# Query products in four 396-column slabs, values turned from a doubled copy, and another order of units in the recurrent mixer

**Profiler page.** One profiled execution on the slowest core, in us unless ns is written; L12 is line 12 of the kernel. 1 busy time (PEld: TensorE's weight loads), 2 busy tenths in 40 slices (PEclk: granted clock), 3 DMA queues, 4 the chain that ended last, 5 costly groups with the idle time before them and its releaser, 6 DMA issues.

```text
span 1163.3 us, 15706 instructions
## 1 busy us (share of the span) xinstructions
PE 1105.2 (95%) x6382; PEld 959.2 (82%) x6382; DVE 710.7 (61%) x939; ACT 571.6 (49%) x819; POOL 29.2 (3%) x42
## 2 busy tenths in 40 slices
PE   5998799999999999998999999999999897999996
PEld 5997588888888789777888888897899786999995
DVE  5768765544558764765565564575566677555555
ACT  6687664443447452554554354454455334444441
POOL 0110010000000000000100000000000000000000
PEclk9999899999999998998999999999999898999998
DMA  9444446556545665000485655554434454556530
GB/s 296 135 126 149 144 152 221 186 174 217 181 145 154 182 199 179 1 1 21 145 263 176 217 181 174 189 182 151 138 115 140 145 182 143 186 177 207 168 132 37
DMA packets 128487, 183.52 MB, mean 158 GB/s; under 512 B 8688, under 2 KB 101040, under 8 KB 128288
## 3 DMA queue, kind: packets, MB, share of 16 engines
q1 hardware_dynamic: 126896, 178.08, 47.0%
q0 software_dynamic: 1232, 4.08, 1.1%
q10 hardware_dynamic: 288, 0.36, 0.1%
HBM read 181.45 MB, written 1.05 MB: 157 GB/s over the span
## 4 chain that ended last, share of the span: by engine, by line
PE 87%; DVE 7%; ACT 3%; issue 2%; DMA 1%; POOL 0%; POOLq 0%; SPq 0%; DVEq 0%; ACTq 0%
PE bank L537 82%; PE bank L540 5%; DVE wlo L1693 1%; ACT whi L1200 1%; DVE xres L1699 1%; DMA raw<-in_a_w_in 1%; ACT L1189 1%; DVE rr L1874 1%; DVE ii L1693 0%; ACT work L1189 0%; DVE bn L2470 0%; ACT xc L1189 0%; DVE work L1693 0%; POOL rstd L485 0%; DVE o L1693 0%
## 5 line engine op out<-in xcount | busy, mean ns | idle before, releaser
L1693 DVE TENSOR_TENSOR wlo<-raw,whi 128x2048 fp32r<-128x2048 f32 (+2 forms) x173 | 391.7, 2269 | 166.3 <-ACT whi L1200 165.2
L1200 ACT CAST whi<-raw 128x2048 fp32r<-128x2048 f32 (+2 forms) x173 | 326.3, 1892 | 88.1 <-PE bank L537 87.6
L537 PE MATMUL bank<-xth,whi 128*128 128x256 f32 x704 | 203.4, 289 | 1.2 <-issue 0.8
L537 PE MATMUL bank<-whi,xth 128*128 128x512 f32 (+1 forms) x512 | 201.3, 397 | 1.8 <-DVE xtl L1693 1.8
L537 PE MATMUL bank<-xtl,whi 128*128 128x256 f32 x704 | 201.4, 286 | 0.0
L537 PE MATMUL bank<-xth,wlo 128*128 128x256 f32 x704 | 201.3, 286 | 0.0
L537 PE MATMUL bank<-wlo,xth 128*128 128x512 f32 (+1 forms) x512 | 197.0, 389 | 0.0
L537 PEld LDWEIGHTS bank<-xth,whi 128*128 128x128 f32 x704 | 137.3, 195 | 3.5 <-issue 2.8
L537 PE MATMUL bank<-whi,xtl 128*128 128x512 f32 (+1 forms) x512 | 138.6, 389 | 0.0
L537 PEld LDWEIGHTS bank<-xtl,whi 128*128 128x128 f32 x704 | 137.3, 195 | 0.6
L537 PEld LDWEIGHTS bank<-xth,wlo 128*128 128x128 f32 x704 | 137.0, 195 | 0.0
(11 more groups left out here) (250 smaller groups left out, 1284.7 us busy)
## 6 DMA issues: line engine op xcount, KB each, us to landing
raw<-in_ffn_w_gu SPq DMA_DIRECT2D x88, 512.0 KB, 5.1
raw<-in_w_ff SPq DMA_DIRECT2D x32, 1024.0 KB, 5.2
raw<-in_ffn_w_down SPq DMA_DIRECT2D x22, 1024.0 KB, 5.0
raw<-in_w_in SPq DMA_DIRECT2D x20, 1024.0 KB, 5.1
raw<-in_a_w_in SPq DMA_DIRECT2D x12, 1024.0 KB, 7.8
raw<-in_a_w_out SPq DMA_DIRECT2D x6, 1024.0 KB, 5.0
raw<-in_kv_w SPq DMA_DIRECT2D x6, 1024.0 KB, 5.3
raw<-in_b_w_q SPq DMA_DIRECT2D x6, 1024.0 KB, 6.3
```

The costliest lines, as they stand in the source:

```text
L537: return pe.matmul(out_, lhs, rhs, start=start, stop=stop, skip_group_check=True)
L1200: act.copy(whi[u % N_SPLIT][0:np_, 0:n], raw[u % N_RAW][0:np_, 0:n]).then_inc(sig["rounded"], 1)
L1693: return dve.tensor_tensor(out_, x, y, op)
```

**Starting point.**

| what | value |
|---|---|
| time, median of 3 | 1165.23 us |
| the profiled execution: time, span | 1165.14 us, 1163.3 us |
| busy: PE, DVE, ACT | 1105.2 us (95%), 710.7 us (61%), 571.6 us (49%) |
| mean matmul of 512 columns, of 256 columns | 389 ns, 286 ns |
| 75 to 90 us: PE, DVE, ACT busy of 15.00; PE clock | 15.00, 8.81, 14.88; 1.00 |
| 90 to 100 us: PE, DVE, ACT busy of 10.00; PE clock | 5.93, 9.93, 9.93; 1.00 |
| 100 to 110 us: PE, DVE, ACT busy of 10.00; PE clock | 8.97, 8.79, 6.81; 0.83 |
| 130 to 137.4 us: PE, DVE, ACT busy of 7.40; PE clock | 1.37, 6.56, 1.49; 0.83 |
| 137.4 to 152 us: PE, DVE, ACT busy of 14.60; PE clock | 14.57, 9.38, 6.99; 0.85 |
| 383.2 to 393.7 us: PE, DVE, ACT busy of 10.50; PE clock | 8.65, 9.10, 5.22; 1.00 |
| 451 to 466.2 us: PE, DVE, ACT busy of 15.20; PE clock | 14.36, 6.33, 3.46; 0.77 |

**Computes.**

```python
# mixer: x and y are halves of one product; r, i are gates of the convolved x
xc = conv4(h @ w_in_x) + conv_b
r, i = sigmoid(xc @ w_ra + b_ra), sigmoid(xc @ w_ix + b_ix)    # block-diagonal
s = scan(exp(-8 * softplus(-lam) * r), sqrt(1 - a*a) * i * xc) # a: the decay just named
h = h + (gelu(h @ w_in_y) * s) @ w_out
# attention: queries and branch gates come from one matrix
qg = hn @ w_q                       # 16 heads x 96 columns, then 48 gate columns
q, gates = qg[:, :1536], sigmoid(qg[:, 1536:] + bias)
kc, vc = mlp_k(blocks(k_cmp)), mlp_v(blocks(v_cmp))   # 15 compressed blocks per group
o = g0 * attend(q, kc, vc) + g1 * attend(rope(q), ks, vs) + g2 * attend(rope(q), kw, vw)
```

**Modification.** In the mixer the order of units changes, so that all x units come before the last two gate groups and two y units come last; each recurrence, GELU and product becomes a step of its own between the splits of two units (ScalarE and VectorE). The bank of the unit `y4` is chosen apart. In the attention the query matrix with its gate columns is four slabs of 396 columns and no unit of its own for the gates; the values of the compressor are doubled by GpSimd into a copy and turned by one transposition in place of a transposition and a product with the identity; the hidden layer of the compressed values is laid out four times, so that one product fills all four row groups in place of four products. Slab numbers after the first attention shift by one.

```diff
+QW = (H1 * DQK + 3 * H1) // 4
-        order0 = [("x", 0), ("x", 1), ("y", 0), ("x", 2), ("y", 1), ("x", 3), ("y", 2), ("g", 0), ("g", 1),
-                  ("x", 4), ("y", 3), ("x", 5), ("y", 4), ("g", 2), ("g", 3), ("y", 5)]
+        order0 = [("x", 0), ("x", 1), ("y", 0), ("x", 2), ("g", 0), ("x", 3), ("y", 1), ("g", 1), ("x", 4),
+                  ("x", 5), ("y", 2), ("g", 2), ("y", 3), ("g", 3), ("y", 4), ("y", 5)]
...
-            add_w(("q", c // 2, c % 2), rows(a["b_w_q"][0], 4 * (c % 2), 4, 512 * (c // 2), 512))
-        add_w(("gates1",), rows(a["b_w_q"][0], 0, KD, H1 * DQK, 3 * H1))
+            add_w(("q", c // 2, c % 2), rows(a["b_w_q"][0], 4 * (c % 2), 4, QW * (c // 2), QW))
...
+            pool.wait_ge(sig["slab_act"], 2)
+            pool.wait_ge(sig["slab_dve"], 2)
+            for t in range(NT):
+                pool.tensor_copy(v_twice[:, t, :].rearrange("p (g r v) -> p g r v", g=G1, r=2),
+                                 kv[:, t, G1 * DQK:G1 * (DQK + DV)].rearrange("p (g v) -> p g v", g=G1)[:, :, None, :]
+                                 .to_broadcast([P, G1, 2, DV])).then_inc(sig["v_twice"], 1)
...
-                            src = kv[:, t, off + (g + j) * dh:off + (g + j + 1) * dh]
-                            at = lambda r0: banks[bk][r0:r0 + dh, S * j + P * t:S * j + P * (t + 1)]
-                            m = tr(at(0), src)
                             if twice:
-                                m = mm(at(dh), src, ident, True, True)
+                                src = v_twice[:, t, n_out * (g + j):n_out * (g + j + 1)]
+                            m = tr(banks[bk][0:n_out, S * j + P * t:S * j + P * (t + 1)], src)
...
-            hi, lo = take(("gates1",))
...
-            for p4 in range(4):
-                ps_ = slice(32 * p4, 32 * p4 + NC)
-                for g in range(G1):
-                    for h_ in range(2):
-                        m = mm(banks[2][ps_, DV * g:DV * (g + 1)], hidT[:, 1, h_, NC * g:NC * (g + 1)], w2v[:, h_, :],
-                               h_ == 0, h_ == 1)
-                m.then_inc(sig["vc_made"], 1)
+            for g in range(G1):
+                for h_ in range(2):
+                    m = mm(banks[2][:, DV * g:DV * (g + 1)], hidT4[:, h_, g, :, :].rearrange("p r c -> p (r c)"),
+                           w2v[:, h_, :], h_ == 0, h_ == 1)
+            m.then_inc(sig["vc_made"], 1)
+            q_unit()
             scores_c(1, (2, 3))
...
+            gate_group(1)
+            input_pair(4)
+            recurrence_exp(1)
+            input_pair(5)
+            take_and_finish(("y", 2))
+            recurrence_scan(0)
+            recurrence_scan(1)
+            gelu(2)
+            gate_group(2)
+            split_ahead(("y", 3))
+            recurrence_exp(2)
+            product(0)
+            gelu(3)
+            gate_group(3)
+            product(1)
+            split_ahead(("y", 4))
+            recurrence_exp(3)
+            product(2)
+            split_ahead(("y", 5))
+            recurrence_scan(2)
+            recurrence_scan(3)
+            gelu(4)
+            gelu(5)
```

More of the change, by code:

```diff
@@ L180, in build @@
         kv = sb("kv", [P, NT, KV], F32, ph)
-        q = sb("q", [P, NT, H1 * DQK], F32, ph)
+        q = sb("q", [P, NT, 4 * QW], F32, ph)
         gb = sb("gb", [P, 3 * H1], F32, ph)
@@ L194, in build @@
         x2l = sb("x2l", [P, KD, S], F32R, q2)
-        bkh = sb("bkh", [DQK, CB, G1 * NC], F32R, q2)
-        bkl = sb("bkl", [DQK, CB, G1 * NC], F32R, q2)
+        q3 = ExitStack()
+        bkh = sb("bkh", [DQK, CB, G1 * NC], F32R, q3)
+        bkl = sb("bkl", [DQK, CB, G1 * NC], F32R, q3)
+        q3.close()
+        hidT4 = sb("hidT4", [P, 2, G1, 4, 32], F32, q2)
         q2.close()
@@ L291, in build @@
         cmp_w += [rows(a["cmp_w1_v"], k0, 8, 0, CH) for k0 in (0, 8)]
-        for c, src in enumerate(cmp_w):
-            add_w(("hid", c), src)
-            add_w(("q", c // 2, c % 2), rows(a["b_w_q"][0], 4 * (c % 2), 4, 512 * (c // 2), 512))
-        add_w(("gates1",), rows(a["b_w_q"][0], 0, KD, H1 * DQK, 3 * H1))
+        for c in range(8):
+            if c < 6:
+                add_w(("hid", c), cmp_w[c])
+            add_w(("q", c // 2, c % 2), rows(a["b_w_q"][0], 4 * (c % 2), 4, QW * (c // 2), QW))
         for u in range(4):
@@ L299, in build @@
         w_in2 = a["w_in_2"][0]
-        for s_, c0 in ((7, 2 * WA), (8, 3 * WA), (9, 4 * WA), (10, 5 * WA)):
-            if s_ == 8:
+        for s_, c0 in ((8, 2 * WA), (9, 3 * WA), (10, 4 * WA), (11, 5 * WA)):
+            if s_ == 9:
                 for u in range(4):
@@ L370, in build, with rnn_last_use @@
         rnn_place = {use: x_ for x_, use in enumerate(rnn_uses)}
+        LATE = len(rnn_uses) - 2
         def rnn_bank(x_):
-            return BANK_ORDER[(x_ + 1) % 8]
+            return BANK_ORDER[((LATE - 6 if x_ == LATE else x_) + 1) % 8]
+        def rnn_last_use(x_):
+            return LATE - 6 if x_ == LATE else x_ - 8
         def rnn_freed(x_):
@@ L511, in gpsimd_program @@
             pool.memset(pc[:, :, :, NC:32], 0.0).then_inc(sig["pc_zero"], 1)
+            pool.wait_ge(sig["unit_used"], U[("hid", 3)] + 1)
+            pool.memset(hidT4[:, :, :, :, NC:32], 0.0).then_inc(sig["hT_zero"], 1)
             root(4)
@@ L704, in tensor_program @@
                     if x_ >= 8:
-                        pe.wait_ge(*rnn_freed(x_ - 8))
+                        pe.wait_ge(*rnn_freed(rnn_last_use(x_)))
                     for mtx in range(2):
@@ L820, in q_all @@
             def q_all():
-                for s_ in range(3):
-                    yield from project_pieces(4 + s_, ("q", s_), x2h, x2l, 512, SLAB_BANKS[4 + s_],
+                for s_ in range(4):
+                    yield from project_pieces(4 + s_, ("q", s_), x2h, x2l, QW, SLAB_BANKS[4 + s_],
                                               slab_done(2 + s_))
@@ L837, in load_c @@
             def load_c(g, bks, waits):
-                s_ = (0, 1, 2, 2)[g]
-                pe.wait_ge(sig["slab_act"], 5 + s_)
-                pe.wait_ge(sig["slab_dve"], 5 + s_)
+                pe.wait_ge(sig["slab_act"], 5 + g)
+                pe.wait_ge(sig["slab_dve"], 5 + g)
                 for t in range(NT):
@@ L934, in load_group @@
                 else:
-                    pe.wait_ge(sig["slab_dve"], 6)
+                    pe.wait_ge(sig["slab_dve"], 8)
                 pe.wait_ge(sig["q_rot"], g + 1)
@@ L965, in weights_T @@
                 else:
-                    pe.wait_ge(sig["g1_sum"], 1)
+                    pe.wait_ge(sig["slab_act"], 8)
                 pe.wait_ge(sig["probs"], i + 1)
@@ L1023, in slab2 @@
             def slab2(s_):
-                if s_ == 7:
+                if s_ == 8:
                     return project_pieces(s_, ("slab2", s_), xth, xtl, 512, (4, 5), ([], []), 3, opening(3, 3))
-                waits = slab_done(s_ - 1) if s_ > 8 else ([(sig["qk_made"], 1)], [(sig["qk_made"], 2)])
+                waits = slab_done(s_ - 1) if s_ > 9 else ([(sig["qk_made"], 1)], [(sig["qk_made"], 2)])
                 return project_pieces(s_, ("slab2", s_), xth, xtl, 512, (2, 3), waits)
-            for _ in slab2(7):
+            for _ in slab2(8):
                 pass
@@ L1051, in slabs_b @@
             def slabs_b():
-                yield from slab2(8)
-                for n_, _ in enumerate(slab2(9)):
+                yield from slab2(9)
+                for n_, _ in enumerate(slab2(10)):
                     if n_ < 2:
@@ L1056, in slabs_b @@
                     yield
-                for n_, _ in enumerate(slab2(10)):
+                for n_, _ in enumerate(slab2(11)):
                     if n_ >= 2:
@@ L1121, in values2 @@
                 if i == 0:
-                    pe.wait_ge(sig["slab_act"], 8)
-                    pe.wait_ge(sig["slab_dve"], 8)
+                    pe.wait_ge(sig["slab_act"], 9)
+                    pe.wait_ge(sig["slab_dve"], 9)
                 if kind == "b" and h == 0:
                     pe.wait_ge(sig["gate2_read"], 5 + t)
-                    pe.wait_ge(sig["slab_act"], 11)
-                    pe.wait_ge(sig["slab_dve"], 11)
+                    pe.wait_ge(sig["slab_act"], 12)
+                    pe.wait_ge(sig["slab_dve"], 12)
                 for x_ in range(t + 1):
@@ L1332, in input_pair, with gelu @@
                 late.append(n)
-            def y_pair(n):
-                take_and_finish(("y", n))
+            def gelu(n):
                 bank = rnn_bank(rnn_place[("y", n, 0)])
@@ L1369, in recurrence_scan @@
                 fn(rr[:, cs, :], rr[:, cs, :], ACT.Sqrt).then_inc(sig["sqrts"], 1)
[L1371 to L1403, removed]
@@ new lines, in product @@
+            def product(n):
+                pair = slice(2 * n, 2 * n + 2)
+                act.wait_ge(sig["made"], n + 1)
+                act.wait_ge(sig["unit_used"], U[("g", (2 * n + 1) // 3)] + 1)
+                act.copy(ch[:, pair, :], yy[:, pair, :]).then_inc(sig["p_round"], 1)
```

(148 more changed lines are left out.)

51 lines of the change are left out of this document (10 added, 41 removed).

**Outcome.** The kernel now needs 1.5% less time.

The kernel takes 1148.53 us, the median of four runs (1147.44 to 1148.69), against 1165.2 us before: 16.7 us less, a ratio of 0.9845 with a 95% interval of 0.9817 to 0.9872.

A forecast was written before the change was run, and what follows sets the result against it. TensorE, busy for 95% of the span, was taken to bound the kernel; 12 us less in the first attention and 10 us in the mixer sum to 22 us less, 1143 us, range 1136 to 1151.

The forecast's parts named there:

- The mixer: Mixer: single recurrence steps between units take away most of TensorE's waits for low parts and split weights, 10 us.
- single recurrence steps between the units: Mixer: they should remove 10 us, of at most 12 us of TensorE's waits and some 4 of clock.
- the risk: Mixer: ScalarE, busy 14.88 of 15 us, pays more function changes with table loads; a few microseconds of waiting may stay.
- The attention: First attention: three pieces of TensorE's work shrink, together 12 us less.
- Turning the values: First attention: eight plain transpositions replace 4.7 us of turning, VectorE's sums move up with it; 3.7 us less.
- Slabs and gate columns: First attention: 6.35 us of narrow matmuls go, 192 matmuls of 396 columns add about 2.0 us; 4.3 us gain.
- The compressed values: First attention: their 64 records, 5.37 us, fall to a quarter, 1.3 us; 4.0 us less.
- The sigmoid of the gates: First attention: it now comes just ahead of the scores, but the score products cover it.
- The other side: Mixer: ScalarE and VectorE hold up splits at more units, about 17 us lost, kernel 1170 us; chance of slower 0.04.

**Why the prediction was right in sign and range, and where its terms were too large.**

The forecast was 1143 us, 22 us less, between 1136 and 1151; measured were 1148.5, 16.7 less. The main cause is as forecast: TensorE, busy for 95% of the span, was given less narrow work in the first attention and shorter waits in the mixer. With the attention's part alone the kernel took 1154.8 us (10.9 less than before in that session), and in the mixer TensorE went from its first matmul to the first transposition behind it in 129.98 us in place of 137.14 (7.2 less). How near the forecast came is in part luck: the granted clock, which its terms for the attention leave out, moved single stages by 1 to 4 us.

**The mixer, forecast at 10 us, gave 7.2.** Some 0.4 of that is chance: the mixer's first matmuls run at half pace for 1.6 to 4.6 us, differently from trace to trace, at an estimated cost of 0.7 to 2.0 us; where times below are said to be without the slow start, that is taken off, and the gain is 6.8. The step that failed is that single recurrence steps between the units would take away most of 12 us of waits and some 4 us of clock. They took 6.6 us of the waits, 5.5 stayed, and nearly nothing of the 4 us came: 7.2 less 6.6 leaves 0.6, most of it the slow start, and the clock still fell behind two waits, to 0.50 for 3 us behind the longest. The forecast had named ScalarE, and table loads, as the risk, but priced it at a few microseconds of waiting without counting the loads. They are 1.28 us each, 16 of them up to 140 us; seven fall between 87 and 120 us, where ScalarE is busy for 32.5 of 33 us. The Trainium skill, page "ScalarE: Activation LUTs", section "What ACT_TABLE_LOAD costs", gives a load as about 1283 ns; the trace agrees to the nanosecond. The same section of the Trainium skill adds about 1380 ns of drain to each switch; here the next activation starts 0.01 us after the load, and the instruction ahead of it ended about 0.02 us before, so no such time is seen. With GELU, sigmoid, exponential and square root all computed as tanh, so that two loads were left, the changed kernel's mixer took 121.66 us, 8.3 less, and TensorE waited 0.7 us in it, at a clock of 1.00 behind the slow start. So the loads, through ScalarE's backlog, set the waits that stayed. That the four added loads had eaten the missing 3 us is not the reason: the same edit of the kernel before, with its 12 loads, gained as much (8.5 us against 8.6, both without the slow start). One wait of the remaining 5.5, 2.94 us long, also hung on program order: ScalarE rounded a product, for which it had to stand idle, ahead of a split that it could have made; with the split first the wait was 0.37 us, and from the third output unit to the end of the mixer TensorE needed 21.5 us in place of 24.6.

Of the 6.8 us without the slow start, the new order of units with the recurrences left in lumps gave 3.3; cutting the recurrences into single pieces gave the other 3.5.

**The attention, forecast at 12 us, gave 10.4 on TensorE's timeline up to the first scores against the full keys.** Up to 4 us of that is the clock: with only the mixer changed, the untouched attention came through the same stretch 3.95 us faster in one run, and against that run the change wins 6.5. In the terms of the forecast:

- Turning the values: 3.7 us were forecast, on the step that VectorE's sums move up with the turning. The turning shrank as forecast (by 3.75 us, from its first start to its last end), but the sums moved up by 2.8 only. The end of a split and VectorE's emptying of a slab's bank had been hidden behind the long turning; behind the short one they stand ahead of the copy of the values, which begins 1.0 us after the values are there. This is read from VectorE's timeline; no run changed that order.
- Slabs and gate columns: 4.3 us forecast, about 3.1 measured. The price of a matmul of 396 columns, estimated at 0.18 us, was 0.18. From the first hidden product to the turning of the second hidden layer it was 57.26 us and is 51.68; behind that, 6.35 us of gate columns became 8.83 of two more slab units: 5.58 and 6.35 less 8.83. The rest went to the clock: behind the wait ahead of the hidden layers it was 0.94 over 52 us, against 0.97 over 57 us before. The wait had grown from 1.91 to 3.04 us, but its length doesn't decide it: with the recurrences put back into lumps, and again with one split moved in the mixer, the same code behind the same 3.04 us ran at 0.97 and took 50.44 us in place of 51.68. And the price of 6.35 us was itself one of a lower clock, 0.85; with only the mixer changed the same gate columns took 5.47 us at 1.00.
- The compressed values: 4.0 forecast, 3.6 measured (from 5.30 us, 457.63 to 462.93, to 1.70, 440.36 to 442.06). A quarter of the records took a third of the time: 0.106 us each at a clock of 1.00, where the old ones had taken 0.083 at 0.54.
- Not forecast: from the last query slabs to the first full scores the clock stayed at 1.00. Before, over the gate columns and what follows, it had fallen to 0.74, and to 0.80 from the compressed scores to the first full ones; these last steps took 0.9 us less.

Together 2.8, 3.1, 3.6 and 0.9 make 10.4. The sigmoid of the gates, moved next to the scores, cost nothing: TensorE's wait ahead of the scores is 0.87 us in both kernels.

**The other side**, ScalarE and VectorE holding up the splits for 17 us more than before, did not come: ScalarE was as full as feared, but the pieces let the splits through sooner than the lumps had (5.5 us of waits in place of 8.5 with the recurrences in lumps).

**What to carry to other kernels.**

When two engines carry the splits for a third and other work too, spread the other work one piece per unit. Then count the table loads on the chain of waits as work of their own, at their measured time, before hoping for the rest. And when a step on the path becomes shorter, look for what had been hidden behind it on the engine that comes next: here 1.0 of 3.75 us went back to such steps. Look, too, at what clock the rows ran from which removed work is priced: 48 narrow matmuls took 6.35 us at 0.85 and 5.47 at 1.00.

**What the runs showed of the hardware.**

The granted clock was worth as much as a part of the change. Code that was not touched, behind a wait of the same length (1.91 and 1.90 us), ran at 0.97 of full clock in the kernel before and at 1.00 with only the mixer changed, 57.26 and 55.72 us; the four runs with only the mixer changed lay at 1153.8, 1154.3, 1158.9 and 1159.0 us, with a mean clock of 0.982 in the lower two and 0.976 to 0.977 in the upper. Matmuls of 256 columns started every 0.12 us at the full clock of 2.4 GHz and every 0.21 us behind a wait, at half of it. The mixer's first matmuls kept to 0.21 us for 1.6 us in one trace and for 4.6 in another, with the same code up to there. The Trainium skill, page "TensorE: Matmul & The Clock Gate", Part 1, says that the gate passes all or half of the pulses, and that the number of slow matmuls at a kernel's start varies from run to run; the two spacings and the first matmuls here agree with that. What decides the clock behind a given wait no run here settles. Single runs of these kernels shouldn't be compared below some 5 us without the clock beside them.
